# The third sum of a Strassen-Winograd up phase, formed in another buffer and from SBUF

**Profiler page.** One profiled execution on the slowest core, in us unless ns is written; L12 is line 12 of the kernel. 1 busy time (PEld: TensorE's weight loads), 2 busy tenths in 40 slices (PEclk: granted clock), 3 DMA queues, 4 the chain that ended last, 5 costly groups with the idle time before them and its releaser, 6 DMA issues.

```text
span 769.9 us, 11248 instructions; the slowest of 8 cores (758.7 to 769.9 us)
## 1 busy us (share of the span) xinstructions
PE 733.4 (95%) x4342; PEld 666.0 (86%) x4342; DVE 596.1 (77%) x836; ACT 410.0 (53%) x573; POOL 48.7 (6%) x63
## 2 busy tenths in 40 slices
PE   8999799989999899989998999999999999999996
PEld 6799699979999799989998899899987777678885
DVE  5957589658957694778666798979939888799996
ACT  4635435553345434444345344563246887687885
POOL 0101001001011100100101000000000000000000
PEclk9999899998999999989999999999999999999999
DMA  8674865767478567766776574597217999999991
GB/s 268 200 137 110 218 161 119 193 155 174 109 181 171 125 157 153 176 153 161 146 154 170 127 240 173 151 280 287 65 36 213 324 321 356 313 329 315 332 336 61
DMA packets 49757, 151.09 MB, mean 196 GB/s; under 512 B 4776, under 2 KB 4904, under 8 KB 49448
## 3 DMA queue, kind: packets, MB, share of 16 engines
q1 hardware_dynamic: 38448, 111.95, 45.6%
q0 software_dynamic: 7920, 28.84, 20.8%
q10 hardware_dynamic: 3336, 9.59, 3.6%
HBM read 149.83 MB, written 3.15 MB: 199 GB/s over the span
## 4 chain that ended last, share of the span: by engine, by line
PE 56%; DMA 20%; DVE 13%; issue 5%; ACT 5%; POOL 0%; SPq 0%; DVEq 0%; ACTq 0%; POOLq 0%
DMA w_raw<-weights 20%; PE ps L791 15%; PE ps L793 15%; PE ps L792 15%; DVE f_lo L1813 7%; ACT f_hi L1355 3%; PE ps L1020 2%; PE ps L847 2%; PE ps L859 2%; DVE x L1978 2%; DVE w_lo L608 1%; PE ps L1276 1%; PE ps L1092 1%; ACT w_hi L1346 1%; PE ps L1160 1%
## 5 line engine op out<-in xcount | busy, mean ns | idle before, releaser
L791 PE MATMUL ps<-s_hi,f_hi 128*128 128x320 f32 x560 | 179.0, 320 | 24.7 <-DVE f_lo L1813 24.7
L1813 DVE TENSOR_TENSOR f_lo<-w_raw,f_hi 128x1024 fp32r<-128x1024 f32 x107 | 127.4, 1219 | 90.2 <-ACT f_hi L1355 90.2
L792 PE MATMUL ps<-s_lo,f_hi 128*128 128x320 f32 x560 | 176.4, 315 | 0.0
L793 PE MATMUL ps<-s_hi,f_lo 128*128 128x320 f32 x560 | 176.3, 315 | 0.0
L1355 ACT ACTIVATE f_hi<-w_raw 128x1024 fp32r<-128x1024 f32 x107 | 108.2, 1052 | 83.6 <-DMA w_raw<-weights 37.3
L791 PEld LDWEIGHTS ps<-s_hi,f_hi 128*128 128x128 f32 x560 | 108.4, 194 | 27.3 <-DVE f_lo L1813 27.1
L792 PEld LDWEIGHTS ps<-s_lo,f_hi 128*128 128x128 f32 x560 | 108.7, 194 | 0.1
L793 PEld LDWEIGHTS ps<-s_hi,f_lo 128*128 128x128 f32 x560 | 108.3, 193 | 0.0
L791 PE MATMUL ps<-d_hi,f_hi 128*128 128x320 f32 x312 | 96.8, 310 | 2.8 <-DVE f_lo L1813 1.8
L608 DVE TENSOR_TENSOR w_lo<-w_raw,w_hi 128x1024 fp32r<-128x1024 f32 x75 | 90.5, 1221 | 7.7 <-ACT w_hi L1346 6.5
L792 PE MATMUL ps<-d_lo,f_hi 128*128 128x320 f32 x312 | 96.4, 309 | 0.0
(11 more groups left out here) (235 smaller groups left out, 1276.7 us busy)
## 6 DMA issues: line engine op xcount, KB each, us to landing
w_raw<-weights SPq DMA_DIRECT2D x152, 512.0 KB, 6.3
w_raw<-weights POOLq DMA_DIRECT2D x55, 512.0 KB, 8.1
w_wide<-weights SPq DMA_DIRECT2D x54, 512.0 KB, 10.8
x<-x_in SPq DMA_DIRECT2D x8, 320.0 KB, 8.6
bias_rows<-rel_ext ACTq DMA_DIRECT2D x4, 640.0 KB
bias<-bias_rows ACTq DMA_DIRECT2D x8, 320.0 KB, 8.0
gates<-b_gate ACTq DMA_DIRECT2D x1, 1536.0 KB, 10.3
w_raw<-weights SPq DMA_DIRECT2D x4, 256.0 KB, 8.2
```

Of the source, the lines that this page charges most:

```text
L791: nc.tensor.matmul(dst, sh, mh, start=start, stop=False, skip_group_check=chained)
L792: nc.tensor.matmul(dst, sh, ml, start=False, stop=False, skip_group_check=chained)
L793: return nc.tensor.matmul(dst, sl, mh, start=False, stop=stop, skip_group_check=chained)
L1813: nc.vector.tensor_tensor(f_lo[:, f_slot(p), :], whole_cut(p), f_hi[:, f_slot(p), :].bitcast(F32), ALU.subtract).then_inc(f_lo_done, 1)
```

**Starting point.**

| What | Value |
|---|---|
| Time, median of 3 runs | 772.97 us (771.37 to 831.66) |
| Profiled execution, its time | 771.72 us |
| Its span (slowest core) | 769.9 us (cores 758.7 to 769.9) |
| Mean granted clock of the cores | 0.981 to 0.990 |
| PE busy / PEld busy | 733.4 us (95%) / 666.0 us (86%) |
| DVE / ACT / POOL busy | 596.1 us (77%) / 410.0 us (53%) / 48.7 us (6%) |
| POOL's transfers | 55 of 512 KB; to landing 5.1 us at least, 8.1 median, 13.0 at most |
| HBM read | 149.83 MB |

**Task.**

```python
def swiglu_ffn(h, w_up, w_down):
    a, b = jnp.split(h @ w_up, 2, axis=-1)
    return (jax.nn.silu(a) * b) @ w_down

# D_MODEL = 1024, D_FF = 2816, SEQ = 1024, all float32
x = x + 0.5 * swiglu_ffn(rms_norm(x, ffn1_norm[l]), ffn1_w_up[l], ffn1_w_down[l])
...
y = gates[:, :, 0] * y_conv + gates[:, :, 1] * y_att + gates[:, :, 2] * y_mem
x = x + y @ w_out[l]
x = x + 0.5 * swiglu_ffn(rms_norm(x, ffn2_norm[l]), ffn2_w_up[l], ffn2_w_down[l])
return rms_norm(x, final_norm)
```

**Patch.** The third sum of an up phase (step 5) is now formed in buffer (0,1), after the cut of step 2, by adding to it buffer (1,0), which holds the other three blocks; the source was a weight block in HBM, and is now SBUF. POOL's order of issue is another: the sum of step 3, a wait until it has landed, then the sum of step 5 (up phases), that of step 4, and that of step 1 of the next phase. The cuts of steps 5 and 6 of an up phase are made a step earlier in the order of ScalarE and VectorE, that of step 4 behind the other work of its step, as now also in a pair phase. SyncE waits for other events before it loads buffers (1,0) and (0,1) again. Two small transfers of ScalarE's queue move to later steps.

```diff
-BY_DMA = {1: (1, 1), 4: (1, 0), 3: (0, 0), 5: (0, 1)}
+BY_DMA = {1: (1, 1), 4: (1, 0), 3: (0, 0)}
...
+def ups_before(n):
+
+    return sum(kind == "up" for kind, _ in PHASES[:n])
+
+
+def sum_block(n, j):
+
+
+    return (0, 1) if j == 5 and PHASES[n][0] == "up" else SUMMED[j]
...
     if PHASES[n][0] == "up":
-        return q - (2 if j >= 5 else 3), int(j in (3, 5))
-    return q - (2 if j in (3, 5) else 3), int(j == 3)
+        return q - 3, int(j in (3, 4))
+    return q - (2 if j in (3, 5) else 3), int(j in (3, 4))
...
                     sp.wait_ge(f_lo_done, max(cut_of(n, j) for j in range(UPS)
-                                              if (PLAIN_UP[j] if j in PLAIN_UP else SUMMED[j]) == block) + 1)
+                                              if (PLAIN_UP[j] if j in PLAIN_UP else sum_block(n, j)) == block) + 1)
+                    if block == (1, 0) and PHASES[n][0] == "up":
+
+                        sp.wait_ge(sum_landed[5], 16 * ups_before(n + 1))
...
                 if j == 1:
                     f_raw_wait(pool, f)
                 else:
-                    pool.wait_ge(f_lo_done, cut_of(n, {4: 0, 3: 1, 5: 3}[j]) + 1)
+                    pool.wait_ge(f_lo_done, cut_of(n, {4: 0, 3: 1}[j]) + 1)
                 nc.gpsimd.dma_start(f_raw(f), a["weights"][f_unit(n, BY_DMA[j])],
                                     accum_op=ALU.add).then_inc(sum_landed[j], 16)
 
-            for n in range(len(PHASES)):
-                if n >= 1:
-                    pool.wait_ge(sum_landed[3], 16 * n)
-                add_block(n, 1)
-                if n >= 1 and PHASES[n - 1][0] == "up":
-                    add_block(n - 1, 5)
+            def add_second_sum(n):
+
+                to = f_unit(n, (0, 1))
+                pool.wait_ge(f_lo_done, cut_of(n, 2) + 1)
+                nc.gpsimd.dma_start(f_raw(to), f_raw(f_unit(n, SUMMED[3])),
+                                    accum_op=ALU.add).then_inc(sum_landed[5], 16)
+
+            add_block(0, 1)
+            for n, (kind, _) in enumerate(PHASES):
+                add_block(n, 3)
+
+                pool.wait_ge(sum_landed[3], 16 * (n + 1))
+                if kind == "up":
+                    add_second_sum(n)
                 add_block(n, 4)
-                add_block(n, 3)
+                if n + 1 < len(PHASES):
+                    add_block(n + 1, 1)
```

More of the change, by code:

```diff
@@ L533, in program @@
         f_hi_done, f_lo_done, f_used = sem("f_hi_done"), sem("f_lo_done"), sem("f_used")
-        sum_landed = {j: sem(f"sum_landed{j}") for j in BY_DMA}
+        sum_landed = {j: sem(f"sum_landed{j}") for j in SUMMED}
         last_sum_done = sem("last_sum_done")
@@ L634, in whole_unit @@
             n, j = CUTS[p]
-            return f_down(j) if n == "down" else f_unit(n, PLAIN_UP[j] if j in PLAIN_UP else SUMMED[j])
+            return f_down(j) if n == "down" else f_unit(n, PLAIN_UP[j] if j in PLAIN_UP else sum_block(n, j))
         def whole_cut(p):
@@ L648, in whole_wait @@
             elif PHASES[n][0] == "up":
-                engine.wait_ge(sum_landed[j], 16 * (n - n // 3 + 1))
+                engine.wait_ge(sum_landed[j], 16 * ups_before(n + 1))
             else:
@@ L728, in _ @@
                 if block == 0 and m >= 2 and PHASES[m - 2][0] == "up":
-                    sp.wait_ge(sum_landed[5], 16 * (m - 2 - (m - 2) // 3 + 1))
+                    sp.wait_ge(sum_landed[5], 16 * ups_before(m - 1))
                 elif block == 2 and m >= 2:
@@ L1493, in _ @@
                             form_hi((g - 1) // 2, n)
-                    if (g, i) == (2, 2):
+                    if (g, i) == (2, 5):
                         act.dma_start(mem_tok[:], a["mem_in"]).then_inc(mem_loaded, 16)
@@ L1497, in _ @@
                         round_memory(g - MEM_GROUP)
-                    if g >= MEM_GROUP and g % 2 == 1 and i == 1:
+                    if g >= MEM_GROUP and g % 2 == 1 and i == 4:
                         h = g - MEM_GROUP
```

**Estimate beforehand.** TensorE was taken to bound the kernel, waiting for weight operands. Of 8 us lost per cycle 4.5 would be won, about 23 us over five cycles: 772.97 - 23 = 750 us, range 735 to 769.

**Outcome.** Slower: a run takes 5.0% more time than it did.

The changed kernel takes 810.21 us (median of 4 runs, 809.59 to 811.79), the kernel before 772.17 us beside it. The ratio is 1.0501, with a 95% interval of 1.0476 to 1.0526: 5% slower, where 3% faster had been forecast. HBM reads fell from 149.83 to 144.59 MB, as meant, and the last 300 us are as they were.

The account below looks back on a forecast made before the run.

Parts of the forecast that it names:

- What bounds the kernel: TensorE, waiting for weight operands; waits for sums cost about 41 us in all, about 15 us of it through lost clock.
- The delay of step 4's sum: Issued only after step 3's sum landed, landing after 8 us; leaves TensorE waiting about 2 us in second up phases.
- The rival: Late step-4 sum stalls in-order ScalarE and VectorE; TensorE loses 2 us more per cycle: 783 us; chance 0.07 (over 2% slower).
- The gain for step 5's operand: In the second up phase, operand ready 4 to 6 us earlier, covering its wait of under 4 us.
- The source in SBUF: Step 5's sum in up phases takes its source from SBUF, saving 5 MB of reads.

**Why the prediction was wrong.**

The main cause of the 5% loss is POOL's new order of issue. The fourth step's sum may go out only once the third step's has landed; ScalarE, which works in a fixed order, stands for it, and behind it stands the copy of a result that TensorE needs. With the fourth step's sum put behind the landing of the third's in the kernel before, by POOL's order of issue alone, it was 3.9% slower (812.62 us, against 782.01 for the kernel before measured beside it); with that sum issued ahead of the third's again in the changed kernel, the loss was down to 0.6% (786.60 against the same 782.01 us). On cores 0 to 3 this late issue alone cost 29.3 of the 36.8 us that the whole change cost.

- **What bounds the kernel: right.** The forecast was that TensorE waits for weight operands made by transfers with addition, and that long waits also cost clock. Both grew: TensorE's idle time ahead of the up matmuls by 27.2 us, and its busy time by 10.7, with the granted clock at 0.93 over a window of 90 us where it had been 0.96 over one of 82 with as many matmuls. After a stop of 6.67 us the matmuls came every 0.27 us, where they had come every 0.15 ahead of it, the two levels of 1.2 and 2.4 GHz. The Trainium skill, "TensorE: Matmul & The Clock Gate", section "HAM oscillation — how this bites in real kernels", tells of the same pattern, waits for DMA after which the work starts at the lower clock; this trace agrees.
- **The delay of step 4's sum: seen, but mis-sized, and this was the failed step.** I put its cost at a wait of 2 us, only in the second up phase of a cycle and mostly too short to bring the clock down. TensorE's wait there was 5.7 us on average, nine times, so in both up phases, and the granted clock fell. Two terms were wrong. I let the sum land 8 us after issue; it took 10.6 in the stop of 6.67 us, and 10.7 as the median of the second up phases. And I ended my reckoning at the operand's cut, as if TensorE waited for nothing else. But of that stop 2.0 us passed until the sum landed; then ScalarE still had three cuts and two roundings to make, 4.1 us, before the copy on which TensorE's next step adds. The blocked engine's whole queue counts, not the blocked instruction. I had not worked out the first up phase at all: there TensorE had waited only 1.4 us, so I took it as having room; it came to wait 4.8 to 5.6.
- **The rival was the right one, too cheap.** I had named the stall of ScalarE and VectorE behind the late sum as the way to the other side, at 2 us a cycle and 783 us, with 7% for a loss over 2%. The mechanism is what happened; the span grew by 38.6 us over five cycles, nearly 8 us each.
- **The gain for step 5's operand: it came, and was of no use.** I had counted 2.6 us from an issue that no longer waits for step 3's cuts, and 1.3 to 2.3 us from a shorter flight of step 3's sum, which is 3.9 to 4.9 and was called 4 to 6. In the second up phases of the changed kernel step 3's sum took 8.3 us to land instead of 9.2, and step 5's landed 17.1 us after the issue of step 3's instead of 21.3 (medians over all cores and cycles), so 4.3 us earlier. But step 4's sum, needed before it, now landed after 19.9 us, where it had been 5.7. The gain also hangs on the order of issue: with the new buffer and source alone in the kernel before, the time was unchanged (783.32 against 782.01 us). There step 5's sum went out half a microsecond behind another of POOL's transfers, took 11.3 us to land instead of 9.5, and came no earlier after step 3's than before (12.1 and 12.2 us). That the two transfers share one resource was not tested on its own. The Trainium skill, "DMA: Bandwidth & Descriptors", section "Issuing engines are not separate DMA queues", says that transfers run on the same 16 DMA engines and interleave there, whichever engine started them; that is a possible explanation.
- **The source in SBUF: no gain.** With the source alone changed, at the same place and moment, the transfer took 9.63 us to landing against 9.75, and the time was 0.9967 of that before (0.988 to 1.0055), though 5 MB fewer are read.
- **Where the gain went once step 4's sum was in time.** With step 4's sum back in front, the changed kernel still had step 5's sum 2.1 us earlier than before and its cut a step earlier, and yet was 0.6% slower than the kernel before. ScalarE stood 47.0 us for step 5's sum, and since its cut now came ahead of a copy, TensorE waited 25.7 us for copies where it had waited 21.6 for cuts. Putting the two cuts back in the changed kernel, with the late sum kept, gave only 5.5 us back on cores 0 to 3 (794.2 against 799.7 us). Both repairs in one kernel, the early sum and the late cuts, were not tried, so whether the idea can win stays open.
- **Open.** Two transfers of ScalarE's queue and SyncE's new waits also moved. They stay in the kernel that was 0.6% slower, so they cost about that at most, unless something else in it gained; they were not tried by themselves. Why step 4's sum takes 10.7 us is shown only as far as its place goes. Second behind step 5's sum it took 10.7 us, and 11.7 with no third transfer behind it; first in its cluster, in the kernel before with only this sum put late, it took 8.7 (medians of the second up phases). What in the chip makes the second transfer later was not tested. The 8.7 us kernel lost 3.9% all the same, so the late issue costs more than the longer flight.

**What to carry to other kernels.**

Before a transfer is put behind the landing of another, work out when its reader takes it up in its own fixed order, and what else stands behind that instruction: the price is the delay until the last needed one of these, not until the operand. Sum this for every phase, also for those that had room before. A transfer that is issued earlier, but right behind another, may land hardly earlier: take its time from a place with the same neighbours and the same turn among them. And after a change look again at which of two operands lands last; here it had been step 5's, and became step 4's.

**What the runs showed of the hardware.**

A transfer of 512 KB that adds into SBUF took the same time from SBUF as from HBM (9.63 and 9.75 us at the same place in the kernel; the median over all cores and cycles is 9.5 us for both). Letting the third step's sum fly without that of step 4 shortened it by about 1 us: from 9.2 to 8.3 us in the second up phases and from 6.5 to 5.5 in the first (medians), where the least landing of any was 5.1. Of three such transfers issued by POOL within 1.3 us, the first landed after 8.5 us, the second after 10.7 and the third after 12.6 (medians of the second up phases). So a lower load did not mean shorter landings: with DMA busy 0.61 of the time instead of 0.67, the median of POOL's sums from HBM rose from 8.1 to 10.1 us, as most of them now stand second or third in a cluster.
